# Own tokens of a decoder block in two groups of 64, the first group's expert gathers beside the second group's mixer

## What was changed

The 64 earlier own tokens (group 0) see only the first 512 keys. The kernel now makes keys and values of tokens 0 to 511, works group 0 through both attentions, up, out, norms and routing, and starts its gathers. Between its gather tiles the three engines work the second half of the tokens and the mixer of group 1; then group 1's gathers follow. A tile now holds two heads' experts for 64 tokens (partitions 0 to 63 and 64 to 127), so there are 64 gathers for each group and 128 of 1 MB in all, as before. The products with 64 own tokens are written as two halves of 64 output partitions. Weights `small`, `ksb`, `vsb`, `up`, `out`, `query` and the sub-keys are loaded once for each group. Six row buffers serve group 0 (twelve serve group 1), the diagonal moves from VectorE to ScalarE, and the running sum of the stick-breaking attention from GpSimd to VectorE.

```diff
-NPICK = PH * PK
-ROWBUFS = 11
+G = OWN // 2
+GT = NT // 2
+PAIRS = NHEAD // 2
+RPG = PH // 2
+TILES = RPG * PK
+BEFORE = {"small": (3, 4, 6, 7), "turn": 8, "ksb": (9, 15, 17, 19), "index": (9, 10, 10, 11, 11, 12, 12, 13),
+          "vsb": (21, 23, 25, 27), "sb": (29, 31, 33, 35, 37, 39, 41, 43), "sa": (45, 46, 47, 48), "sa_tail": 49,
+          "up": (50, 51), "merge": 52, "out": (53, 54), "norm": 55, "query": (56, 57, 58, 59)}
+BEST_AT = 13
+ROUTE_AT = (0, 0, 4, 33, 57, 66, 76, 90)
+STORE_AT = 72
+LAG_ACT, LAG_PE = 1, 2
+FIRST_SLOTS = 6
+SECOND_ORDER = (6, 7, 4, 5, 8, 9, 0, 1, 10, 11, 2, 3)
...
 # SyncE, after group 0's queries (the same weights again)
+            sp.wait_ge(sem("q_done"), RPG)
+            load("small1", I["w_small"])
+            load("ksb1", I["w_ksb"])
+            sp.wait_ge(sem("small_done"), NT)
+            load("vsb1", I["w_vsb"])
...
 # TensorE
+            def tiles_to(count):
+                while weighed[0] < count:
+                    j = weighed[0]
+                    pe.wait_ge(sem("diag_done"), j + 1)
+                    for v in range(2):
+                        last = pe.matmul(ps[of_side(v), Y_BANK[j // TILES], :], diag[j % DIAGS],
+                                         rows[slot_of(j)][:, D + v * HALF:D + (v + 1) * HALF], ...)
+                    last.then_inc(sem("y_done"), 1)
+                    weighed[0] += 1
+            def catch_up(s, at):
+                if s:
+                    tiles_to(at - LAG_PE)
...
+            after_attention(0)
+            for t in range(GT, NT):
+                catch_up(1, BEFORE["small"][t - GT])
+                small_tile(t)
+            catch_up(1, BEFORE["turn"])
+            turn_keys(1)
+            for j in range(4):
+                catch_up(1, BEFORE["ksb"][j])
+                sb_keys(1, j)
+                if j == 0:
+                    for h in range(NHEAD):
+                        catch_up(1, BEFORE["index"][h])
+                        index_scores(1, h)
+            for t in range(GT, NT):
+                catch_up(1, BEFORE["vsb"][t - GT])
+                values_tile(t)
+            sb_scores(1, 0)
+            for n in range(NT):
+                catch_up(1, BEFORE["sb"][n])
+                sb_sums(1, n)
+                ...
 # VectorE
+            for n in range(GT):
+                failures(0, n)
+                ...
+            after_attention(0)
+            route(0, 0)
+            keep_double(0)
+            route(0, 1)
+            tiles_to(ROUTE_AT[2])
+            route(0, 2)
+            ...
+            for r in range(TOPK // 8):
+                tiles_to(BEST_AT + r)
+                ...
+                best(1, 1)
 # GpSimd
-                if j >= ROWBUFS:
-                    pool.wait_ge(sem("y_done"), j - ROWBUFS + 1)
+                slot, before = slot_of(j), uses_before(j)
+                if before:
+                    pool.wait_ge(sem("y_done"), before[-1] + 1)
```

More of the change, by code:

```diff
@@ L179, in hybrid_block @@
[L179 to L186, removed]
@@ L236, in ring_wait @@
[L236 to L253, removed]
@@ L260, in hybrid_block, with columns @@
+    def columns(s, n):
+        tile = GT * (s + 1) - 1 - n
+        first = max(0, STEP * tile - G * s)
+        return tile, G - first, first
+    sb_step = lambda s, n: GT * s + n
     with stack, nc.Block() as block:
@@ new lines, in sb_keys @@
+            def sb_keys(s, j):
+                loaded(pe, f"ksb{s}")
+                w = weights_of(f"ksb{s}", KC)
+                if s == 0 and j == 0:
+                    pe.wait_ge(sem("qixT_ready"), 1)
+                if j == 2:
+                    pe.wait_ge(sem("kT_act"), s + 1)
+                if j == 3:
+                    pe.wait_ge(sem("ksb_read"), 4 * s + 1)
+                for k in range(KC):
+                    last = pe.matmul(bank(KSB_BANK[j]), w[:, k, j * P:(j + 1) * P], h_half(s, k), start=(k == 0), stop=(k == KC - 1))
+                last.then_inc(sem("ksb_done"), 1)
@@ new lines, in index_scores @@
+            def index_scores(s, h):
+                if h == 0:
+                    pe.wait_ge(sem("small_read"), GT * (s + 1))
+                    pe.wait_ge(sem("qixT_ready"), 1)
+                    pe.wait_ge(sem("kT_act"), s + 1)
+                    pe.wait_ge(sem("kT_dve"), s + 1)
+                if h >= 2:
+                    pe.wait_ge(sem("rel_done"), NHEAD * s + h - 1)
+                e = slice(h % 2 * HD, (h % 2 + 1) * HD)
+                for half in range(s + 1):
+                    last = pe.matmul(ps[of_side(s), 4 * (h % 2) + half, :], q_T["ix"][e, h // 2 * P + s * G:h // 2 * P + (s + 1) * G],
+                                     k_ixT[half][e, :], start=True, stop=True)
+                last.then_inc(sem("score_done"), 1)
@@ new lines, in values_tile @@
+            def values_tile(t):
+                s, i = divmod(t, GT)
+                loaded(pe, f"vsb{s}")
+                if i == 0:
+                    pe.wait_ge(sem("rel_done"), NHEAD * (s + 1))
+                    pe.wait_ge(sem("qT_ready"), 2)
+                if i >= 2:
+                    pe.wait_ge(sem("ksb_read"), 4 * s + (2 if i == 2 else 4))
+                w = weights_of(f"vsb{s}", KC)
+                for k in range(KC):
+                    last = pe.matmul(bank(VSB_BANK[i]), h_tile(t, k), w[:, k, :], start=(k == 0), stop=(k == KC - 1))
+                last.then_inc(sem("vsb_done"), 1)
@@ new lines, in sb_sums @@
+            def sb_sums(s, n):
+                i = sb_step(s, n)
+                tile, w_q, q0 = columns(s, n)
+                for hb in range(2):
+                    z = ps[:, hb, 0:HB * w_q]
+                    pe.wait_ge(sem(f"m_done{hb}"), i + 1)
+                    last = pe.matmul(z, consts["tri"], m[hb][:, 0:HB * w_q], start=False, stop=(n == 0), skip_group_check=True)
+                    if n:
+                        pe.wait_ge(sem(f"later_done{hb}"), i + 1)
+                        last = pe.matmul(z.rearrange("p (j q) -> p j q", j=HB), consts["minus"],
+                                         later[:].rearrange("p (h q) -> p h q", h=NHEAD)[:, hb * HB:(hb + 1) * HB, q0:G],
+                                         start=False, stop=True, skip_group_check=True)
+                    last.then_inc(sem(f"e_done{hb}"), 1)
@@ new lines, in sb_values @@
+            def sb_values(s, n):
+                i = sb_step(s, n)
+                tile, w_q, q0 = columns(s, n)
+                steps = GT * (s + 1)
+                pe.wait_ge(sem("a_done0"), i + 1)
+                pe.wait_ge(sem("a_done1"), i + 1)
+                for j in range(HB):
+                    for hb in range(2):
+                        h = 2 * j + hb
+                        ins = pe.matmul(ps[hb * HD:(hb + 1) * HD, 2, j * G + q0:(j + 1) * G],
+                                        v_sb[tile // GT][:, tile % GT, h * HD:(h + 1) * HD], a[hb][:, j * w_q:(j + 1) * w_q],
+                                        start=(n == 0 and j == 0), stop=(n == steps - 1), skip_group_check=True)
+                        if j == HB - 1:
+                            ins.then_inc(sem(f"sb_done{hb}"), 1)
@@ new lines, in double_mask, with sa_logits @@
+            def double_mask(s):
+                pe.wait_ge(sem("mask_ready"), s + 1)
+                pe.wait_ge(sem("vsb_read"), GT * (s + 1))
+                for half in range(s + 1):
+                    last = pe.matmul(bank(4 + half), pair[of_side(s), :], work[of_side(s), half * HALF:(half + 1) * HALF],
+                                     start=True, stop=True)
+                last.then_inc(sem("mask2_done"), 1)
+            def sa_logits(s, i):
+                n = PAIRS * s + i
+                if s or i:
+                    pe.wait_ge(sem("mask2_ready"), s + 1)
+                if s and i:
+                    pe.wait_ge(sem("l_read"), n)
+                elif i >= 2:
+                    pe.wait_ge(sem("l_read"), n - 1)
+                for half in range(s + 1):
+                    for u in range(2):
+                        e = slice(u * HD, (u + 1) * HD)
+                        last = pe.matmul(ps[of_side(u), 4 + half if s else 4 + (i + 1) % 2, :],
+                                         q_T["sa"][e, i * P + s * G:i * P + (s + 1) * G], k_saT[half][e, i // 2, :],
+                                         start=True, stop=True, skip_group_check=True)
+                last.then_inc(sem("l_done"), 1)
@@ new lines, in sa_turn @@
+            def sa_turn(s, i):
+                n = PAIRS * s + i
+                pe.wait_ge(sem("p_scaled"), n + 1)
+                if s == 0 and i == 0:
+                    pe.wait_ge(sem("vsb_read"), GT)
+                elif i == 0:
+                    pe.wait_ge(sem("a_done0"), GT + NT)
+                    pe.wait_ge(sem("a_done1"), GT + NT)
+                else:
+                    pe.wait_ge(sem("pT_act"), n)
+                    if s:
+                        pe.wait_ge(sem("pT_dve"), i)
```

(165 more changed lines are left out.)

1478 lines of the change are left out of this document (732 added, 746 removed), and 7 rows, old and new, of the table LOADS.

## The computation

```python
# D_MODEL 1024, SEQ 1024; one layer, f32
ada = silu(c) @ w_ada + b_ada                                # six rows of 1024
h = rmsnorm(x, g_pre_mix) * (1 + scale1) + shift1
# token mixer: q, k, v of 8 stick-breaking heads and of 8 sparse heads (2 kv heads), an indexer, two gates
o_sb = stick_breaking_attention(q_sb, k_sb, v_sb)            # strictly causal
score = sum_h relu(q_ix . k_ix) * w_ix                       # causal; the best 256 keys of each query are kept
o_sa = softmax attention over the kept keys
y = (sigmoid(gate_sb) * (o_sb @ w_up_sb) + sigmoid(gate_sa) * (o_sa @ w_up_sa)) @ w_out
x = x + gate1 * rmsnorm(y, g_post_mix)
h = rmsnorm(x, g_pre_ffn) * (1 + scale2) + shift2
# experts: 8 heads, 2 x 128 sub-keys, top 16 of 16 x 16 sums; 128 experts of 16,384 for each token
q = h @ w_query; s = q . sub_keys; eid, g = top 16 pairs, softmax
y = sum_k g_k * gelu(h . expert_in[eid_k]) * expert_out[eid_k]
x = x + gate2 * rmsnorm(y, g_post_ffn)
```

## Where the time went without the edit

| what | value |
|---|---|
| time, median of 3 (least, most) | 820.6 us (820.36, 821.8) |
| profiled execution, slowest core's span | 790.9 us |
| spans of the 8 cores | 787.4 to 790.9 us |
| PE busy / DVE / ACT | 630.4 / 505.4 / 173.2 us |
| DMA | 206.09 MB, mean 261 GB/s |
| gathers (software queue) | 153.63 MB with the modulation weights (16 MB) |
| 0 to 360 us: PE busy | 334.2 us |
| 400 to 700 us: DMA share, PE busy, DVE busy | 0.99, 207.9 us, 198.8 us |
| 700 to 791 us: DMA share, PE busy, DVE busy | 0.86, 57.0 us, 49.5 us |

### Its profile

The page is one execution under the profiler, slowest core; times in us unless marked ns, Lnnn a source line. Parts: engine busy times, 40 slices in busy tenths (PEclk is TensorE's granted clock), DMA queues, the critical chain, the costliest instruction groups (busy, mean ns, idle before and its releaser), DMA issues.

```text
span 790.9 us, 6495 instructions; the slowest of 8 cores (787.4 to 790.9 us)
## 1 busy us (share of the span) xinstructions
PE 630.4 (80%) x2196; PEld 321.3 (41%) x2196; DVE 505.4 (64%) x1069; ACT 173.2 (22%) x399; POOL 173.3 (22%) x167
## 2 busy tenths in 40 slices
PE   3799998999999999999667686686764857648665
PEld 3745654444444476546443332333322323213221
DVE  6516765999997554224694674946749567585444
ACT  1327513101021376403120110201102010010002
POOL 0100000000000112000615334153341533515400
PEclk9999999999999999999889999899997997979999
DMA  8999474215914630187799999999999999999994
GB/s 262 330 340 320 163 266 159 106 54 188 308 61 141 206 107 1 54 266 266 246 335 341 341 341 328 341 340 347 326 340 338 341 339 336 336 336 337 341 340 150
DMA packets 28691, 206.09 MB, mean 261 GB/s; under 512 B 3697, under 2 KB 3697, under 8 KB 7153
## 3 DMA queue, kind: packets, MB, share of 16 engines
q0 software_dynamic: 21312, 153.63, 56.9%
q1 hardware_dynamic: 7344, 52.04, 20.0%
q10 hardware_dynamic: 2, 0.02, 0.0%
HBM read 205.14 MB, written 0.52 MB: 260 GB/s over the span
## 4 chain that ended last, share of the span: by engine, by line
PE 51%; DMA 29%; DVE 11%; issue 4%; ACT 3%; POOL 1%; SPq 0%; DVEq 0%; ACTq 0%
DMA kv_room<-in_experts,eid 12%; PE ps L706 12%; DMA h_room<-in_experts,eid 11%; PE ps L415 7%; PE ps L517 7%; PE ps L386 6%; PE ps L439 3%; DMA ring<-in_w_ada_cols 3%; DMA ada_room<-in_experts,eid 3%; PE ps L613 2%; PE ps L636 2%; PE ps L525 1%; PE ps L463 1%; PE ps L498 1%; PE ps L528 1%
## 5 line engine op out<-in xcount | busy, mean ns | idle before, releaser
L706 PE MATMUL ps<-kv_room,h_room 128*128 128x512 f32 x232 | 114.4, 627 | 46.2 <-DVE h_room L1282 46.2
L706 PE MATMUL ps<-h_room 128*128 128x512 f32 x192 | 100.3, 662 | 61.3 <-DVE h_room L1282 61.3
L1289 DVE CUSTOM_DVE_ANT_0 kv_room<-kv_room,later 128x1024 f32<-128x1024 f32 x58 | 71.0, 1225 | 60.1 <-DMA kv_room<-in_experts,eid 59.9
L939 ACT ACTIVATE h_room<-h_room 128x1 f32<-128x1 f32 x128 | 26.0, 203 | 306.0 <-DVE h_room L1289 306.0
L1289 DVE CUSTOM_DVE_ANT_0 h_room<-h_room,later 128x1024 f32<-128x1024 f32 x48 | 58.8, 1225 | 51.9 <-DMA h_room<-in_experts,eid 51.8
L706 PEld LDWEIGHTS ps<-kv_room,h_room 128*128 128x128 f32 x232 | 43.0, 197 | 115.3 <-DVE h_room L1282 74.5
L1349 POOL DMA_INDIRECT kv_room<-in_experts,eid x58 | 69.2, 1194 | 88.6 <-PE ps L706 85.4
L1349 POOL DMA_INDIRECT h_room<-in_experts,eid x48 | 54.2, 1130 | 153.7 <-PE ps L706 101.9
L706 PEld LDWEIGHTS ps<-h_room 128*128 128x128 f32 x192 | 37.2, 208 | 120.5 <-DVE h_room L1282 85.1
L1055 DVE SCALAR_TENSOR_TENSOR ada_row<-ada_room,small_sb,ada_row 128x512 f32<-128x512 f32 x64 | 48.1, 752 | 14.4 <-DMA ada_room<-in_w_ada_rest 12.0
L1306 POOL DMA_DIRECT2D ada_room<-in_w_ada_rest x16 | 8.7, 545 | 221.3 <-DVE ada_row L1055 160.3
(11 more groups left out here) (212 smaller groups left out, 812.2 us busy)
## 6 DMA issues: line engine op xcount, KB each, us to landing
ada_room<-in_w_ada_rest POOLq DMA_DIRECT2D x16, 1024.0 KB, 6.0
ring<-in_w_gate SPq DMA_DIRECT2D x4, 2048.0 KB, 11.8
ring<-in_w_ada_cols SPq DMA_DIRECT2D x3, 2048.0 KB, 18.5
ring<-in_w_query SPq DMA_DIRECT2D x3, 2048.0 KB, 12.9
h_room<-in_xT SPq DMA_DIRECT2D x16, 256.0 KB, 18.2
ring<-in_w_up SPq DMA_DIRECT2D x2, 2048.0 KB, 12.9
ring<-in_w_out SPq DMA_DIRECT2D x2, 2048.0 KB, 9.9
ring<-in_w_qix SPq DMA_DIRECT2D x2, 1024.0 KB, 25.3
```

The source lines that it names most:

```text
L706: last = pe.matmul(bank(half), diag[j % DIAGS], rows[j % ROWBUFS][:, D + half * HALF:D + (half + 1) * HALF], start=(j == 0), stop=(j == NP ...
L939: act.activation(gelus[:, j:j + 1], dots[:, j:j + 1], ACT.Gelu).then_inc(sem("gelu_done"), 1)
L1289: dve.tensor_tensor_reduce(in_row, in_row, h2, 1.0, 0.0, ALU.mult, ALU.add, dots[:, j:j + 1]).then_inc(sem("dot_done"), 1)
```

## A guess before measuring

TensorE was taken to bound the kernel up to the first gather, the DMA engines after it. The span 288 + 401 + 69 + 8 + 14 = 780 us plus 18 of gaps gave 798, time 828 us, range 800 to 860.

## Timing with the edit

Change in run time: +12.7%.

The changed kernel takes 924.7 us (median of 4, 919.9 to 936.2) against 820.5 us (819.4 to 821.8) before: a ratio of 1.127, 95% interval 1.1244 to 1.1296. It is slower, where 828 us with a range of 800 to 860 had been forecast. One number needs a word: the kernel before has two levels, 791 to 795 us in 11 of its 14 later runs and 818 to 833 us in the other three, in which two of the eight cores ran 25 us or more longer at a lower clock; its four times of 820 us are near the upper level and its profiled span of 790.9 us belongs to the lower one, against which the changed kernel is 1.17 times as long.

What follows compares the result with a forecast made beforehand.

Steps and rivals of the forecast that it cites:

- before the first gather TensorE is the limit and after it the DMA engines: Whole kernel: TensorE nearly always busy up to the first gather, DMA engines the bound after; change shortens the first stretch.
- 69 us of second loads: Weights loaded again for group 1: about 23 MB at 340 GB/s of the full queues, adding 69 us.
- 8 us of late ones: First group's query weights: some 8 us of their loads still come after the start of the gathers.
- 18 us of gaps: DMA queues during gathers: group 0's six buffers, released late, and the chain to group 1's first routing leave gaps, 18 us.
- the likelier outcome was a slower kernel (0.57): Whole kernel: slower with chance 0.57, faster by over 0.2% with 0.38, within 0.2% with 0.05.
- half as long for half the tokens: Ahead of the first gather: keys and values 55 to 28 us each, search 78 to about 42, attention four steps, not eight.
- The first gather at 288 us: End of group 0's mixer: attention starts near 207 us, ends near 248, first gather at 288, 89 us sooner.
- The products in halves of 64 output partitions as cheap as whole ones: TensorE products: two halves run side by side and should cost no more; 61 ns each where whole ones take 130.
- The strongest way to the other side: Between gather tiles: mixer steps fit, so the DMA queues never run dry; time 810 us; no separate chance given.
- 30 us between span and time: Whole kernel: step from the forecast span of 798 us to the forecast time of 828 us.

Runs made afterwards that it cites:

- one that ran beside it: Changed kernel with tiles 0 to 3 taken among group 0's query products, ahead of its third and fourth query groups; 927.8 us (921.3 to 930.7).

## Review

### Why the prediction was wrong

**The main cause.** The change hides 64 gathers, 200 us of DMA at 3.13 us each, behind what the engines still have to do after the first gather: the first group's last three query groups and the second group's mixer. But that work is longer than the gathers. With group 0's gathers and tiles left out, it took 287 to 312 us (median of the cores 298), 245 to 263 of them the second group's mixer alone. The 64 tiles' own work, in one fixed order with the mixer steps on TensorE, ScalarE and VectorE, added 49 us (347 us with the tiles computed but no gather issued), and the gathers another 33 (380 us in all, the median of the cores; 387 on the slowest). On the slowest core 387 us stand where the gathers alone would take 200, against a first gather that starts only 58 us sooner: 187 us lost, less the 58 won, are 129 of the 131 us by which the span grew.

**The clock's part.** TensorE's granted clock was 0.83 to 0.86 in this stretch, and 0.69 to 0.77 with the tiles left out. If every busy microsecond of TensorE is counted as shorter in proportion, an estimate for the full clock is 328 to 337 us for the changed kernel, 297 to 303 with the tiles and no gathers, and 229 to 238 with neither. So the clock explains at most some 50 of the 380 us, and the work without tiles is longer than the 200 us of gathers at the full clock too. On this count the tiles' own work is some 66 us, near the 69 us of 64 products of 1.08 us.

**Point by point.**
- That before the first gather TensorE is the limit and after it the DMA engines: right for the kernel before, and still right for group 1's gathers (DMA share 0.98). For the stretch between it failed: the sum gave it the 200 us of gathers, 69 us of second loads, 8 us of late ones and 18 us of gaps, 295 in all, as if the DMA queues stayed the limit. The length of group 1's mixer was never summed and set against that; without a single gather or tile the stretch already takes 298 us, as much as the whole 295. This is the step that failed, by 92 us of the 124 by which the span was missed (798 forecast, 922 measured).
- That the likelier outcome was a slower kernel (0.57): the direction came true, but not for the reasons given. The two that it added up, second loads and gaps, are worth 14 to 18 us and at most 33 us here.
- Why the mixer is not half as long for half the tokens: the projections do halve (55 us for the values of all tokens before, 28 us for those of half at the full clock). The attentions do not: 44 us for group 0 (clock 0.77) and, with no tiles among it, 110 us for group 1 (clock 0.60 and 0.69; about 82 at the full clock by an estimate that counts TensorE's busy time as shorter in proportion to the clock), against 68 us for both groups together before. There are 4 and 8 steps instead of 8, each a chain through three engines, and group 1's sparse attention comes behind the other one instead of between its steps. In those 110 us the second group's search for the best keys also stands in VectorE's way: its 32 rounds of 2.5 us are 80 us for 64 tokens, as long as the 78 us for all 128 before, and the first group's search comes on top. The query products do not halve either: 7.3 us at the full clock for two heads of 64 tokens, where one head of 128 tokens took 3.8. Each record loads 128 x 128 weights; for 32 records the loads fill 3.65 of the 3.79 us with 64 columns, and 3.65 of the 3.81 us with 128 columns before. So they are paid twice.
- The second loads at 69 us: with all eleven cut to 64 columns the kernel took 910.2 us, 14 us less than the changed kernel and 18 less than one that ran beside it. Their traffic falls into time in which the DMA engines wait for others, and cannot be added to a sum in which they are not the limit.
- The gaps from six buffers, 18 us: the sign was right, the place was not. Group 0's gathers did wait, 305 us in total, for the product of the tile that gives the buffer back; but that product was late because mixer steps stood before it. With four tiles taken earlier, among the first group's query products, the longest gap, 43 us, became three of 16, 18 and 37 us, and the time did not fall (927.8 us).
- The first gather at 288 us: it came at 319. The attention starts at 232 us, not 207: VectorE's last modulation sum waited 12 us for its piece of weights, which was on its way for 15.8 us while the loads of the up and out weights, 4 MB issued at 213 us, were in flight (such a piece took 7.7 us in the median). That these loads held it up is likely and was not tried. And the first query group took 13.9 us, since the clock was at half (0.50, 1.2 GHz) from 299 to 375 us. With 28 idle products ahead of it that group took 7.3 us and the first gather came at 309 us; the kernel then took 905.9 us.
- The products in halves of 64 output partitions as cheap as whole ones: right. A tile's product took 1.08 us.
- The strongest way to the other side, mixer steps that fit between the tiles: it would have given 810 us. The steps do not fit: beside them the DMA engines stood at a share of 0.68.
- 30 us between span and time, taken over from before: 2 us here, and 2 us too in a later run of the kernel before (793.2 us, longest core 791.4). The profiled span and the times of before were not of the same executions, and their difference was no constant.

**What the fixed order does to the attention.** In the changed kernel one step of group 1's stick-breaking attention with its two tiles takes 10.2 us. ScalarE's timeline shows a part of it: the gelus of each pair of tiles need one table of functions, and the next step the other one again:

```profile
553.42 1.28 ACT L998 ACT_TABLE_LOAD   x1
554.72 0.20 ACT L998 ACTIVATE sig<-sig 128x1 f32<-128x1 f32 x1
...
556.45 1.28 ACT L137 ACT_TABLE_LOAD   x1
557.74 0.38 ACT L1027 ACTIVATE q_room<-ps 128x256 f32<-128x256 f32 x1
```

That is 2.6 us of loads in each step. The Trainium skill, page "ScalarE: Activation LUTs", section "What ACT_TABLE_LOAD costs", gives the load as about 1,283 ns for every set, with a drain of about 1,380 ns beside it. The load is 1.28 us in this trace; no drain shows, as the next activation starts 0.02 us behind the load. With 30 of the 32 rounds of the search for the best keys left out this step still took about 10 us, so the search is not its limit, and the chain that ended last in that run goes through both loads. That the step would be shorter without them was not tried.

**Open.** How much the lower clock truly costs: the estimates above count all of TensorE's busy time as on the path. And whether another order of the same steps, or the attentions woven as before, would bring the work behind the first gather under 200 us.

### What to carry to other kernels

Before a transfer is hidden behind work, sum that work on its own, from the rows that it has today, and set it against the transfer; a stage of dependent steps or of weight-loading products can keep nearly its full length for half the tokens, and splitting it in two can double it (here the query products took 29 us for each group at the full clock and 30 for all before, the search 80 us for one group and 78 for all before). When streams of work share in-order engines, their times on the limiting chain add, and a freer buffer, less traffic or an emptier side engine then changes little. A busy share of 88% does not make an engine the limit: leave half its work out and look.

### What the runs showed of the hardware

- Two products of 128 x 64 weights into the two halves of the output partitions ran side by side with 512 columns as well: 1.08 us for a pair (4 records) against 1.88 us for two products of 128 x 128.
- In the changed kernel the granted clock was 0.78 to 0.81 in 75 to 210 us on all eight cores, while TensorE was 97 to 99% busy with dense products; the same 135 us had 1.00 on all eight before, at 96 to 97% busy. The same products of 128 x 512 took 8.66 us for 16 records there and 7.08 at 1.00. The Trainium skill, page "TensorE: Matmul & The Clock Gate", section "Seeing it yourself", describes a peak-current limit that sets a whole die to 13/16 of the clock, 0.81, once three of its cores run dense products. The level agrees. The rest does not agree: the kernel before, dense on all cores too, had 1.00, and in three later runs only one pair of cores had 0.81 in 100 to 140 us or a little less (cores 0 and 1 with the narrow second loads, 4 and 5 with the idle products, 6 and 7 with the search left out), while the other two cores of the die were at 0.91 to 1.00. What decides it is not shown.
- Query products with 64 columns, which kept TensorE 98% busy from 299 to 330 us, ran at the half clock (0.50) in 300 to 375 us. TensorE had idled from 213 to 232 us before, and worked with short waits at 0.77 from 232 to 276. With 20 idle products of 512 columns in that idle time and 8 more in the short waits just ahead of the queries, the first two groups ran at the full clock (7.3 us each), and the third, from 315 us, at half again (7.1 us for 32 records, where 3.8 is the full clock's).
